# The five-tap convolution of an mLSTM input, moved from full-array matmuls to four 64x64 tiles of the TensorE array

### What is the reference?

```python
def centred_depthwise_conv(x, w, b):
    ch = x.shape[-1]
    y = lax.conv_general_dilated(x, w[:, None, :].astype(x.dtype), window_strides=(1,),
                                 padding=[(CONV_WIDTH // 2, CONV_WIDTH // 2)],
                                 dimension_numbers=('NWC', 'WIO', 'NWC'), feature_group_count=ch)
    return y + b.astype(x.dtype)
...
    qk = jax.nn.silu(centred_depthwise_conv(qk_pre, conv_w, conv_b))
    q, k = jnp.split(qk, 2, axis=-1)
```

### What was edited?

Features come in pairs of groups, 2m and 2m+1, and a program on the host lays the weight columns and the taps out so that the array's row half i (partitions 64i to 64i+63) of both groups' `raw` holds the features of output group 2m+i. `conv_pair` then runs, for each tap, four matmuls of 64 rows, 64 output columns and 512 moving columns: row half i, column half j, from `raw` group 2m+j into partition half j of the bank of output group 2m+i. Twenty matmuls, all 64x64, stand where ten of 128x128 stood. The two row halves write two different banks, so a pair needs both banks 6 and 7 free at its start. The eight groups go 0,1 in tile 1; 2,3 in tile 2, ahead of `turn_qk` and `values`; 4,5 at the end of tile 2; 6,7 in tile 3. The order of the contents of banks 6 and 7 in a block, with v0 to v3 for the values of its tiles and c0 to c7 for the groups, was v0 v1 c0 c1 v2 c2 c3 c4 c5 c6 v3 c7 and is now v0 v1 c0 c1 c2 c3 v2 c4 c5 v3 c6 c7. In the last block the pairs alternate between banks 6, 7 and 4, 5.

```diff
-                        if b:
-                            cv_order += [("c", 8 * (b - 1) + f) for f in ((), (0, 1), (2, 3, 4, 5, 6), (7,))[ti]]
+                for b in range(NB):
+                    cv_order += [("v", 4 * b), ("v", 4 * b + 1)]
+                    if b:
+                        cv_order += [("c", 8 * (b - 1) + f) for f in range(4)]
+                    cv_order.append(("v", 4 * b + 2))
+                    if b:
+                        cv_order += [("c", 8 * (b - 1) + f) for f in (4, 5)]
+                    cv_order.append(("v", 4 * b + 3))
+                    if b:
+                        cv_order += [("c", 8 * (b - 1) + f) for f in (6, 7)]
...
+                def conv_bank(n):
+                    if n < 8 * NB - 8:
+                        return ps[6 + cv_place[("c", n)] % 2]
+                    return ps[(6, 7, 4, 5)[n % 4]]
...
-                        for k5 in range(5):
-                            mm = pe.matmul(ps[6 + m % 2][:, :], Dg[:, f, k5, :], raw[b % 2][:, f, k5:k5 + 512], start=(k5 == 0), stop=(k5 == 4))
-                        mm.then_inc(pe_conv, 1)
+                    def conv_pair(b, m):
+                        n = 8 * b + 2 * m
+                        if b < NB - 1:
+                            wait_cv_free(cv_place[("c", n)])
+                            wait_cv_free(cv_place[("c", n)] + 1)
+                        elif m == 0:
+                            pe.wait_ge(dve_v, NT)
+                            pe.wait_ge(act_conv, n)
+                        elif m == 1:
+                            pe.wait_ge(act_fm, 12 * NB)
+                        else:
+                            pe.wait_ge(act_conv, n - 2)
...
                         for k5 in range(5):
+                            for i, j in ((0, 0), (1, 0), (0, 1), (1, 1)):
+                                rs, cs = slice(64 * i, 64 * i + 64), slice(64 * j, 64 * j + 64)
+                                mm = pe.matmul(conv_bank(n + i)[cs, :], Dg[rs, 2 * m + j, k5, rs], raw[b % 2][rs, 2 * m + j, k5:k5 + 512], start=(k5 == 0), stop=(k5 == 4))
+                        mm.then_inc(pe_conv, 2)
...
+                            if ti == 2:
+                                conv_pair(tb - 1, 1)
+                                turn_qk(p - 2)
                             values(p)
-                            turn_qk(p - 2)
+                            if ti != 2:
+                                turn_qk(p - 2)
...
-                            for f in ((), (0, 1), (2, 3, 4, 5, 6), (7,))[ti]:
-                                conv(8 * (tb - 1) + f)
+                            if ti:
+                                conv_pair(tb - 1, (0, 2, 3)[ti - 1])
...
+    crossed = np.arange(1024).reshape(4, 2, 2, 64).transpose(0, 2, 1, 3).reshape(-1)
```

More of the change, by code:

```diff
@@ L364, in values @@
                         mm.then_inc(pe_v, 1)
[L366 to L370, removed]
+                    def conv_pair(b, m):
[10 more added lines that the diff above has]
+                            pe.wait_ge(act_conv, n - 2)
+                        if m == 0:
                             pe.wait_ge(pool_edge, edges_done(b))
@@ L432, in pe_stage1 @@
                                     turn_x(2, 3)
-                    for f in range(4):
-                        conv(8 * (NB - 1) + f)
+                    conv_pair(NB - 1, 0)
+                    conv_pair(NB - 1, 1)
                     turn_qk(NT - 2)
-                    for f in range(4, 8):
-                        conv(8 * (NB - 1) + f)
+                    conv_pair(NB - 1, 2)
+                    conv_pair(NB - 1, 3)
                     turn_qk(NT - 1)
@@ L459, in conv @@
                     def conv(n):
-                        m = cv_place[("c", n)]
-                        act.wait_ge(pe_conv, n + 1)
+                        act.wait_ge(pe_conv, n // 2 * 2 + 2)
                         if n == 8 * NB - 4:
@@ L465, in conv @@
                             act.wait_ge(qk_out[n % 4], 16 * (n // 4))
-                        act.activation(out=conv_st(n), in_=ps[6 + m % 2][:, :], func=AF.Silu, bias=convb[:, n % 8:n % 8 + 1]).then_inc(act_conv, 1)
+                        act.activation(out=conv_st(n), in_=conv_bank(n)[:, :], func=AF.Silu, bias=convb[:, n % 8:n % 8 + 1]).then_inc(act_conv, 1)
                     for tt in range(4):
@@ L499, in act_stage1 @@
                                     features(tb, 4 * ti)
+                                if ti == 2:
+                                    conv(8 * (tb - 1) + 2)
+                                    conv(8 * (tb - 1) + 3)
                                 turned(p - 2)
-                                for f in ((), (0, 1), (2, 3, 4, 5, 6), (7,))[ti]:
+                                for f in ((), (0, 1), (4, 5), (6, 7))[ti]:
                                     conv(8 * (tb - 1) + f)
@@ L1729, in _prep_shared @@
     qcols = np.concatenate([np.arange(h * 64, (h + 1) * 64) for h in heads])
-    cols = np.concatenate([qcols, np.arange(512, 768), np.arange(2816, 2832), np.arange(768, 1792),
+    crossed = np.arange(1024).reshape(4, 2, 2, 64).transpose(0, 2, 1, 3).reshape(-1)
+    cols = np.concatenate([qcols, np.arange(512, 768), np.arange(2816, 2832), 768 + crossed,
                            np.arange(2304, 2816), np.arange(1792, 2304)])
@@ L1745, in _prep_shared @@
     sh["ropesin"] = np.ascontiguousarray(sin.reshape(NT, 128, 32).transpose(1, 0, 2))
-    sh["convwT"] = np.ascontiguousarray(inp["conv_w"][0].reshape(5, 8, 128).transpose(2, 1, 0))
+    sh["convwT"] = np.ascontiguousarray(inp["conv_w"][0][:, crossed].reshape(5, 8, 128).transpose(2, 1, 0))
     sh["convbT"] = np.ascontiguousarray(inp["conv_b"][0].reshape(8, 128).T)
```

### What did one profiled run look like?

How to read it: one execution, slowest core, us unless ns; L and a number is a source line. 1 busy time by engine, 2 the same in 40 slices (tenths; PEclk the granted TensorE clock), 3 DMA queues, 4 the chain that set the end, 5 groups by cost and what they waited for, 6 DMA issues and landing times.

```text
span 2459.3 us, 55047 instructions; the slowest of 8 cores (2443.4 to 2459.3 us)
## 1 busy us (share of the span) xinstructions
PE 2244.9 (91%) x19329; PEld 1180.1 (48%) x19478; DVE 1100.4 (45%) x2096; ACT 1357.6 (55%) x1739; POOL 572.1 (23%) x872
## 2 busy tenths in 40 slices
PE   2999999888899999999898879999999999999997
PEld 1444444444555565555555434444444444444443
DVE  2656665211256666666555432424242425252522
ACT  1455544799999999999999941212121212121210
POOL 2323332111334454444333300101010101010100
PEclk9999999999999999999999989999999999999998
DMA  9723331533545544434221374343434343435241
GB/s 168 166 84 91 102 88 43 128 67 87 102 114 115 121 109 111 105 86 124 66 80 61 98 159 139 117 140 125 141 125 142 121 145 120 146 120 155 103 138 43
DMA packets 135130, 276.46 MB, mean 112 GB/s; under 512 B 16592, under 2 KB 45520, under 8 KB 132944
## 3 DMA queue, kind: packets, MB, share of 16 engines
q1 hardware_dynamic: 114464, 218.26, 29.9%
q0 software_dynamic: 20400, 54.67, 11.9%
HBM read 253.56 MB, written 68.71 MB: 131 GB/s over the span
## 4 chain that ended last, share of the span: by engine, by line
PE 55%; ACT 28%; issue 6%; DMA 5%; DVE 3%; SPq 2%; POOL 1%; ACTq 1%; DVEq 0%; another core or an unknown queue 0%; POOLq 0%
ACT s_PT L1170 26%; PE psall L1549 12%; PE psall L1555 12%; PE psall L1522 8%; PE psall L356 6%; PE psall L993 3%; PE psall L374 2%; PE psall L1012 2%; DMA out<-s_x2b 2%; PE psall L383 2%; PE psall L363 2%; DMA s_x<-xa_s 2%; PE psall L1501 1%; PE psall L388 1%; DMA s_convb<-convbT 1%
## 5 line engine op out<-in xcount | busy, mean ns | idle before, releaser
L1170 ACT ACTIVATE s_PT<-psall 128x1024 bf16<-128x1024 f32 x1024 | 944.6, 1101 | 11.3 <-PE psall L993 9.3
L993 PE MATMUL psall<-s_q_t,s_KT 64*128 64x512 bf16 x2048 | 402.2, 385 | 93.6 <-ACT s_PT L1170 85.9
L1601 ACT ACTIVATE s_sg<-psall 128x512 f32<-128x512 f32 x176 | 104.9, 596 | 465.2 <-PE psall L1549 465.2
L1012 PE MATMUL psall<-s_Vaug,s_PT 128*128 128x65 bf16 x8192 | 342.8, 195 | 3.4 <-issue 2.7
L1012 PEld LDWEIGHTS psall<-s_Vaug,s_PT 128*128 128x128 bf16 x8192 | 280.3, 98 | 121.0 <-issue 120.2
L1549 PE MATMUL psall<-s_KT,s_wgt 128*128 128x512 bf16 x1379 | 331.3, 380 | 5.8 <-ACT s_KT L1588 2.6
L1555 PE MATMUL psall<-s_KT,s_wut 128*128 128x512 bf16 x1381 | 330.0, 379 | 1.4
L1669 DVE TENSOR_TENSOR s_hid<-s_sg,psall 128x512 bf16<-128x512 f32 x176 | 120.8, 687 | 452.4 <-PE psall L1555 445.6
L1522 PE MATMUL psall<-s_wdT,s_hid 128*128 128x512 bf16 x1375 | 307.4, 379 | 5.0 <-DVE s_x2b L1643 2.3
L1549 PEld LDWEIGHTS psall<-s_KT,s_wgt 128*128 128x128 bf16 x1408 | 137.6, 98 | 172.5 <-issue 8.8
L1522 PEld LDWEIGHTS psall<-s_wdT,s_hid 128*128 128x128 bf16 x1408 | 136.9, 98 | 169.3 <-issue 6.1
(11 more groups left out here) (182 smaller groups left out, 2725.1 us busy)
## 6 DMA issues: line engine op xcount, KB each, us to landing
s_wgt<-wg_s SPq DMA_DIRECT2D x176, 256.0 KB, 2.7
s_wut<-wu_s SPq DMA_DIRECT2D x176, 256.0 KB, 2.7
s_xt<-x SPq DMA_DIRECT2D x36, 512.0 KB, 7.7
s_xt<-xa_s SPq DMA_DIRECT2D x26, 512.0 KB, 4.8
s_xt<-w_ada POOLq DMA_DIRECT2D x32, 256.0 KB, 5.3
s_QK<-qk_s SPq DMA_DIRECT2D x32, 256.0 KB, 4.6
out<-s_Osb POOLq DMA_DIRECT2D x16, 512.0 KB, 3.4
out<-s_x2b POOLq DMA_DIRECT2D x16, 512.0 KB, 4.0
```

The source lines that it names most:

```text
L993: mm = pe.matmul(ps[2 * sl + e][:, :], KT[hp:hp + 64, kt * 128:(kt + 1) * 128], q_t[qb % 2][hp:hp + 64, pr, :], start=True, stop=True)
L1012: mm = pe.matmul(ps[4 + 2 * e][:, qs * 65:(qs + 1) * 65], PT[g % 6][:, e * 512 + qs * 128:e * 512 + (qs + 1) * 128], Vaug[:, kt, e, :], st ...
L1170: act.activation(out=PT[g % 6][:], in_=psall[:, sl * 1024:(sl + 1) * 1024], func=AF.Exp, scale=0.125).then_inc(act_exp, 1)
L1601: act.activation(out=sg[n % 2][:], in_=ps[2 * (j % 2)][:, :], func=AF.Silu).then_inc(act_sg, 1)
```

### How fast was the old version?

| | |
|---|---|
| median of 3 runs | 2460.22 us (2458.56 to 2461.72) |
| the profiled execution | 2461.01 us; span of its slowest core (core 2) 2459.3 us |
| spans of the 8 cores | 2443.4 to 2459.3 us |
| granted TensorE clock, mean of a core | 0.991 to 0.994 of 2.4 GHz |
| TensorE, ScalarE, VectorE, GpSimd busy | 91%, 55%, 45%, 23% of the span |
| stage 1 | about 0 to 470 us |
| convolution matmuls (L374), recorded up to 460 us | 276, 66.0 us busy, mean 379 ns of one, 4.3 us idle in front of them |

### What was expected?

It took TensorE to bound stage 1 and ScalarE attention. Waits and gains +0.4, start of four tiles +3.0 and clock +4.0 made +7.4 us on the profiled 2461.0, 2468.4, thus 2468 us as median; range 2459 to 2492.

### Faster or slower?

Run time stayed within half a per cent, up by 0.46%.

The changed kernel takes 2471.06 us (median of 10 runs), the one before 2460.18 in the same comparison; the ratio is 1.0046, with a 95% interval from 1.0033 to 1.0058. It is slower by about 11 us. The table follows the profiled executions, of before and of the change, along the kernel; each number is the mean over the 8 cores.

The account below looks back on a forecast made before the run.

Parts of the forecast that it names:

- The waits of a block: Stage 1: TensorE waits 2.85 us before tile 3's pair, 1.53 in block 6, about 1.2 for the sigmoid.
- start of four tiles: Each convolution pair: three steps between first and fourth tile cost 0.1 us, +3.0 us over 30 pairs, bounds 0 and +23.
- change of tile size: Between 64-row and full tiles: 0.10 us a change, up to 60 changes, counted 0; 5.6 us if cover were gone.
- Rival C: Convolution pairs: weight loads bound them at 4 x 92 ns a tap, +23 us, with the clock 2484 to 2492; chance 0.13.
- A block at full clock: Blocks 1 to 5 with squares: each ends 0.86 us later than before, +4.3 us in all, before unknown costs.
- The 1.05 us that block 6 was to keep: Block 6, without squares: of 2.58 us won, 1.05 stay after tile 3's wait of 1.53.
- that lost cover: Block 7 lacks `turn_x`, which gave the copies some 0.45 us of cover in each tile; put at 0.
- The clock: Stage 1: clock falls behind the 2.85 us wait, three falls at 1.4 us each, +4 us, bounds 0 and +12.
- The end of stage 1: First convolution to attention's table load: ScalarE bounds it, 9.0 us instead of 11.94, a gain of 2.9.
- B: Whole kernel: nothing but the waits, tiles start together and the clock holds; +0.4, 2460.6 us; chance 0.12.
- D: Convolution pairs: column tiles don't run side by side, a pair takes 4.34 us, 2558 us in total; chance 0.05.
- A: Tile 3: the values' copy keeps up, full blocks keep 2.0 us each, 18 us less in total, 2442; chance 0.10.

Follow-up runs that it names:

- Experiment 1: Changed kernel with VectorE copying tile 3's values out of PSUM ahead of its three qkf operations; ratio 0.9974 against the kernel before.
- experiment 3: Changed kernel with the four squares of blocks 2 to 5 moved behind ScalarE's feature copies in tile 1; ratio 0.9998 against the kernel before.
- experiment 4: Changed kernel with GpSimd's first four adaLN weight loads issued only once attention's first queries have landed; one time, 2470.82 us, no ratio.
- experiment 5: Changed kernel with tile 3's values copied early, squares of blocks 2 to 5 moved to tile 1, queries loaded ahead of four weight loads; ratio 0.9968.
- the fourth edit: GpSimd's four adaLN weight loads wait until attention's first queries have landed; alone on the changed kernel 2470.82 us, no ratio.
- experiment 8: Changed kernel with tile 3's values copied early and squares of blocks 2 to 5 moved, queries' load left alone; ratio 0.9965 against the kernel before.
- The same three edits: Early values copy in tile 3, squares moved to tile 1, queries ahead of weight loads; ratio 1.0006 on the kernel before, 0.9968 on the changed one.
- experiment 2: Changed kernel with the same new order and banks, but ten full 128x128 matmuls a pair and uncrossed features; ratio 1.0162 against the kernel before.
- experiment 7: Changed kernel with 12 unread 240-column matmuls put into TensorE's wait in tile 3 of blocks 1 to 5; ratio 1.0032 against the kernel before.

### Why was the prediction right or wrong?

The forecast of 2468 us stands 3 under the measured 2471.06, and slower was the likeliest case. That it came so near is in part luck, the sum of misses that cancel (below, by stretch).

**The waits of a block: right.** Predicted were 2.85 us ahead of tile 3's pair and 1.53 in block 6, measured 2.59 and 1.36. The brackets count from the end of the last transpose; by the prediction's own count, from 5.10 us behind the end of pair 4,5, the waits are 2.76 and 1.54 (core 0, 347.08 to 354.94 and 400.32 to 406.96). From pair 4,5's end to its release 7.95 us were predicted, and 347.08 to 354.94 is 7.86. Ahead of tile 2's `values` about 1 was predicted, 0.73 measured. The sigmoid was put at 1.2, though 0.48 and the SiLU of 0.58 make 1.06: 0.96 in block 2 of core 0, whose clock held, and 0.35 in block 5, whose features ran slow and were themselves the cover. Experiment 1 shows that the wait for the copy decides the sign, and experiment 3 that the squares are half of it. The Trainium skill, "TensorEngine Tiling (Array Packing)", section PSUM Bottleneck, says that the PSUM copy may become the bottleneck once tiling speeds TensorE up. The trace agrees: 23.5 of the 25.5 us that TensorE idles in front of the convolution end with a copy of the values.

**A pair: right, its parts partly.** 1.21 us stands at the low end of the predicted 1.2 to 1.3. But the term *start of four tiles* (+0.1 a pair, +3.0 us) was put in the wrong place: the four tiles of a tap start within 10 ns of each other (336.523, 336.527, 336.530, 336.533), and taps follow at 0.215 us. About 0.03 us a pair is left for a stagger. The other 0.09 is *change of tile size* on the way out: from the last tap's start to the next full matmul 0.31 us pass, not 0.216. I had counted that as covered by a wait, and in block 5 it is: pair 2,3 starts 0.14 us after the second SiLU of pair 0,1 is over (340.505 to 340.649), and behind pair 4,5 comes the wait of 2.59 us. Rival C, loads in a row, is out. My estimate from the Trainium skill, "TensorE: Matmul & The Clock Gate", section LDWEIGHTS, of 53 ns a load and the last tile 0.2 us late, isn't borne out: the loads take 106 ns in the mean and lie side by side.

**A block at full clock: right in size.** Predicted were +0.86 us and +0.4 for the tiles' start, 1.3 together, measured +1.1.

**Blocks 6 and 7.** The 1.05 us that block 6 was to keep aren't there, it takes 50.0 as before. From its first convolution to its features it keeps 1.08 (core 0: 389.89 to 408.17, before 379.99 to 399.35), and loses them again at the first pair of block 7. The pair at the start of a block waits 0.43 us behind `turn_x` and 0.88 in block 7, which has no `turn_x`; before, it waited 0.05 us at most. I had named that lost cover and booked it at 0. Block 7 gives back some 0.6 us from its first convolution to its features (18.91 to 18.28).

**The clock: right in kind, too large.** The falls came where they were expected, 2 to 4 on a core. The term was +4 us; the falls of blocks 2 to 5 come to 2.4 a core, since a fall costs 1.1 and not 1.4, after the sigmoid's wait has absorbed its part. Block 1 adds some 0.6 (55.7 in the mean, less 54.1 and the 1.1 of a block at full clock).

**The end of stage 1: the step that failed.** The prediction had "Now ScalarE bounds it", 9.0 us, a gain of 2.9. From last feature to first exp the mean went from 14.4 to 14.1. Core 0 before, one row of TensorE and two of ScalarE:

```profile
469.47 0.61 PE L993 MATMUL psall<-s_q_t,s_KT 64*128 64x512 bf16 x4 [2.26 <-DMA s_q_t<-q_s]
...
468.37 1.28 ACT L1174 ACT_TABLE_LOAD   x1
...
470.58 1.92 ACT L1170 ACTIVATE s_PT<-psall 128x1024 bf16<-128x1024 f32 x2
```

And ScalarE after, behind the wait of 6.74 us that TensorE's row of experiment 4 shows:

```profile
474.53 1.28 ACT L1199 ACT_TABLE_LOAD   x1
...
480.16 1.94 ACT L1195 ACTIVATE s_PT<-psall 128x1024 bf16<-128x1024 f32 x2 [3.32 <-PE psall L1018]
```

ScalarE was indeed done early, 8.77 us from the first of these convolutions to the table load (465.76 to 474.53) where 9.0 were predicted, but the queries' load was not: it is issued at 467.45 us, when the last feature is in, and lands some 12 us later beside four weight loads. Before, TensorE waited 2.26 us for this load on core 0, but ScalarE, behind a longer convolution, was later still and set the 14.4 us of every core; with ScalarE early the load is what ends last, 6.74 us behind TensorE. The prediction put this load at nothing: it had no term for it. Experiment 4 shows the size of what it holds back, 3 us, and that it would not have reached the end of the kernel either.

**Not in the sum.** The first convolution comes 1.5 us later than before. 0.4 of it is the first pair's own wait for the values' copy. The other 1.1, and the 1.8 between first and last exp, are not explained: the first convolution comes at 121.0 and 121.2 us with the order of before and at 121.8 to 122.6 in the profiles with pairs, and the time from first to last exp scatters from 953.7 to 957.5 without following an edit (it is 960.4 in experiment 5, which holds what the fourth edit gives back). No run isolates either.

**The rivals.** B is out, since the clock fell; C and D are out with the pair of 1.21 us; A did not come with the change; experiment 8 shows its mechanism, at half its size. By stretch: from the first convolution to the last feature the prediction's terms give +10.0 us (4.3, less 1.05, 2.8 for 28 pairs and 4 for the clock) where 7.7 came; at the end -2.7 (the gain of 2.9, less 0.2 for two more pairs) where -0.3 came; and 2.9 us that no term had.

### What carries over to other kernels?

A faster array shortens only what the copies out of PSUM leave open. Before halving a matmul, look for who frees the bank it writes and how long after TensorE's arrival he will be done: here one copy stood 2.1 us behind TensorE at no cost, and became a wait of 2.6. Mend that order with the change, not after it. The same three edits were worth nothing on the kernel before and turned +0.46% into -0.32% on the changed one. And where a stretch is shortened, ask also which load was running under it.

### What did the runs show of the hardware?

Four 64x64 tiles that write two banks, two partition halves each, run fully side by side at 512 columns: 20 matmuls in 1.21 us, their 20 loads of 106 ns with them. From the last 64x64 tap to the next full matmul it is about 0.09 us more than a matmul's step; a cost of entering the tiles behind a wait was not seen. In tile 3 of blocks 2 to 5 the granted clock fell from 1.00 to its half behind waits of 2.59 us, in 17 of 32 cases, mostly in every second block of a core. The tiles aren't needed for it: with full 128x128 matmuls (experiment 2) it fell behind waits of 2.68 us in 25 of 32. It never fell there behind 1.36 us (experiments 3 and 7). In block 1 it fell on some cores in experiments 1, 5, 7 and 8 too, behind the sigmoid's wait of 2.20 us, and in experiment 3 behind that one or tile 3's of 2.58. Why only in some blocks and on some cores at the same wait is open.
